# Second mixer: bias and mask summed by an accumulating transfer, scores of positive sign

**Profiler page.** The page is one execution under the profiler, slowest core; times in us unless marked ns, Lnnn a source line. Parts: engine busy times, 40 slices in busy tenths (PEclk is TensorE's granted clock), DMA queues, the critical chain, the costliest instruction groups (busy, mean ns, idle before and its releaser), DMA issues.

```text
span 1370.5 us, 20296 instructions; the slowest of 8 cores (1362.8 to 1370.5 us)
## 1 busy us (share of the span) xinstructions
PE 1262.4 (92%) x8333; PEld 1130.0 (82%) x8333; DVE 605.0 (44%) x1130; ACT 556.4 (41%) x1114; POOL 166.0 (12%) x202
## 2 busy tenths in 40 slices
PE   3799999999989889999999999999789899879997
PEld 2396665778869889999999999998577788769996
DVE  0644544466562762322323221026721433467765
ACT  1544445353454552222222222225432444567665
POOL 1001000100002510000000001002520441110001
PEclk9999999999999999999999999999899999989998
DMA  8815446556533212222222222222253343237774
GB/s 262 263 33 182 155 154 230 194 177 203 171 97 123 78 61 78 77 71 71 76 77 77 74 70 72 81 89 91 67 165 119 122 144 105 110 123 245 247 230 145
DMA packets 49916, 178.47 MB, mean 130 GB/s; under 512 B 5520, under 2 KB 11072, under 8 KB 44448
## 3 DMA queue, kind: packets, MB, share of 16 engines
q1 hardware_dynamic: 38976, 116.65, 26.5%
q0 software_dynamic: 10848, 60.53, 13.6%
HBM read 174.08 MB, written 3.08 MB: 129 GB/s over the span
## 4 chain that ended last, share of the span: by engine, by line
PE 77%; DVE 8%; ACT 4%; DMA 4%; SPq 3%; issue 2%; DVEq 1%; ACTq 0%; POOL 0%; POOLq 0%
PE psum L823 14%; PE psum L824 13%; PE psum L825 13%; PE psum L1286 6%; PE psum L1287 5%; PE psum L888 3%; PE psum L890 3%; PE psum L889 3%; DMA w_raw<-in_w 3%; PE psum L839 3%; SPq L637 2%; DVE w_lo L1795 1%; ACT w_hi L1364 1%; DVE x L2130 1%; DMA ada_first_w<-in_ada 1%
## 5 line engine op out<-in xcount | busy, mean ns | idle before, releaser
L1795 DVE TENSOR_TENSOR w_lo<-w_raw,w_hi 128x1024 fp32r<-128x1024 f32 (+1 forms) x202 | 245.5, 1224 | 362.8 <-ACT w_hi L1364 362.3
L1364 ACT ACTIVATE w_hi<-w_raw 128x1024 fp32r<-128x1024 f32 (+1 forms) x202 | 207.2, 1033 | 47.3 <-DMA w_raw<-in_w 46.7
L823 PE MATMUL psum<-hm_hi,w_hi 128*128 128x320 f32 x704 | 218.4, 310 | 5.1 <-DVE w_lo L1795 3.0
L825 PE MATMUL psum<-hm_hi,w_lo 128*128 128x320 f32 x704 | 217.6, 309 | 0.0
L824 PE MATMUL psum<-hm_lo,w_hi 128*128 128x320 f32 x704 | 217.5, 309 | 0.0
L823 PEld LDWEIGHTS psum<-hm_hi,w_hi 128*128 128x128 f32 x704 | 132.1, 188 | 6.2 <-DVE w_lo L1795 2.8
L824 PEld LDWEIGHTS psum<-hm_lo,w_hi 128*128 128x128 f32 x704 | 132.1, 188 | 0.2
L825 PEld LDWEIGHTS psum<-hm_hi,w_lo 128*128 128x128 f32 x704 | 132.1, 188 | 0.0
L888 PE MATMUL psum<-h_hi,w_hi 128*128 128x320 f32 (+4 forms) x320 | 107.1, 335 | 3.4 <-DVE h_lo L1800 2.1
L823 PE MATMUL psum<-ff_hi,w_hi 128*128 128x320 f32 x352 | 109.3, 311 | 1.0 <-DVE sq_sum L2172 1.0
L2172 DVE TENSOR_TENSOR sq_sum<-rstd,psum 128x640 f32<-128x640 f32 x22 | 18.1, 821 | 206.2 <-PE psum L825 206.1
(11 more groups left out here) (328 smaller groups left out, 2543.3 us busy)
## 6 DMA issues: line engine op xcount, KB each, us to landing
w_raw<-in_w SPq DMA_DIRECT2D x167, 512.0 KB, 4.1
ada_w<-in_ada POOLq DMA_DIRECT2D x40, 1024.0 KB, 6.1
w_raw<-in_w SPq DMA_DIRECT2D x34, 448.0 KB, 3.3
ada_first_w<-in_ada SPq DMA_DIRECT2D x16, 512.0 KB, 11.8
bias_c<-in_relbias POOLq DMA_DIRECT2D x8, 640.0 KB, 4.5
x_in<-in_x SPq DMA_DIRECT2D x4, 1024.0 KB, 19.9
x<-in_x POOLq DMA_DIRECT2D x1, 2560.0 KB, 14.0
cache_ck<-in_cache_ck POOLq DMA_DIRECT2D x8, 256.0 KB, 4.2
```

The lines of the kernel that those rows point to most:

```text
L823: mm(out, tile(w_hi, g, kk), hi, start=first, stop=False)
L825: return mm(out, tile(w_lo, g, kk), hi, start=False, stop=last)
L1364: A(w_hi[t % RING][:, 0:w], w_raw[t % RING][:, 0:w], ACT.Copy).then_inc(S["w_high"], 1)
L1795: V.tensor_tensor(w_lo[t % RING][:, 0:w], w_raw[t % RING][:, 0:w], w_hi[t % RING][:, 0:w].bitcast(F32), ALU.subtract).then_inc(S["w_split" ...
```

**Starting point.**

- time, median of 3 runs: 1373.83 us (1373.2 to 1380.37)
- profiled execution, its own time: 1372.33 us
- its span, slowest core (all: 1362.8 to 1370.5): 1370.5 us
- PE / PEld busy: 1262.4 us (92%) / 1130.0 us (82%)
- DVE / ACT / POOL busy: 605.0 / 556.4 / 166.0 us
- chain that ended last: PE 77%, DVE 8%, ACT 4%, DMA 4%, SPq 3%
- bias loads (640 KB, 8 of them): 4.5 us from issue to landing, median
- GpSimd's subtractions (128x1280, 8 of them): 2957 ns each, median
- granted TensorE clock, mean of the slowest core: 0.974

**Reference program.**

```python
def attend(q, k, v, bias, valid, sinks):
    s = jnp.einsum('bqhgd,bkhd->bhgqk', q, k).astype(jnp.float32) * (d ** -0.5) + bias
    if valid is not None:
        s = jnp.where(valid, s, NEG)
    if sinks is None:
        p = jax.nn.softmax(s, axis=-1)
    ...

def mixer_c(h, j, W, cache):
    q, k, v = jnp.split(h @ W['w_in_c'][j], 3, axis=-1)
    bias_fn = lambda qp, kp: relpos_bias(table, qp, kp)
    ...
```

**Patch.** GpSimd negates the mask once. For each pair it copies the negated mask into the two halves of the bias buffer by two transfers inside the core, waits for them, and issues the load of the bias as a transfer that adds to what stands there. The queries' scale is positive; VectorE adds and takes the maximum, and, after a drain, multiplies the 128x1 maximum by -1; the exponential has scale 1. The quads' bias is loaded as before and no longer negated by GpSimd.

```diff
+            nc.gpsimd.tensor_scalar(mask_c[:, :], mask_c[:, :], -1.0, None, ALU.mult)
+            pool.drain()
 
             def bias_in(p):
                 i = p % 3
                 if p >= 3:
                     pool.wait_ge(S["cs_dve"], 2 * (p - 2))
-                pool.dma_start(bias_c[i][:, :, :], I["relbias"][p]).then_inc(S["bias_raw"], 16)
-                pool.wait_ge(S["bias_raw"], 16 * (p + 1))
-                nc.gpsimd.tensor_tensor(bias_c[i][:, :, :], mask_c[:, :].unsqueeze(1).to_broadcast([128, 2, MAIN]), bias_c[i][:, :, :],
-                                        ALU.subtract).then_inc(S["bias_neg"], 1)
+                for e_ in range(2):
+                    pool.dma_start(bias_c[i][:, e_, :], mask_c[:, :]).then_inc(S["bias_raw"], 16)
+                pool.wait_ge(S["bias_raw"], 32 * (p + 1))
+                pool.dma_start(bias_c[i][:, :, :], I["relbias"][p], accum_op=ALU.add).then_inc(S["bias_sum"], 16)
...
             def quad_bias_in(g):
...
-                pool.wait_ge(S["bias_s_raw"], 64 * (g + 1))
-                nc.gpsimd.tensor_scalar(bias_s[i][:, :], bias_s[i][:, :], -1.0, None, ALU.mult).then_inc(S["bias_s_neg"], 1)
...
-                        last = A(q_c[i % 2][:, :], src[:, 128:256], ACT.Copy, scale=QSCALE)
+                        last = A(q_c[i % 2][:, :], src[:, 128:256], ACT.Copy, scale=CSCALE)
...
-                    A(probs_c[p % 2][:, e_, :], probs_c[p % 2][:, e_, :], ACT.Exp, scale=-1.0, bias=st_c[:, p % 2, e_, 0:1],
+                    A(probs_c[p % 2][:, e_, :], probs_c[p % 2][:, e_, :], ACT.Exp, scale=1.0, bias=st_c[:, p % 2, e_, 0:1],
...
             def c_score(p):
-                dve.wait_ge(S["bias_neg"], p + 1)
+                dve.wait_ge(S["bias_sum"], 16 * (p + 1))
...
-                    V.tensor_tensor_reduce(out=probs_c[p % 2][:, e_, :], in0=ps2(3 + 2 * e_, MAIN), in1=bias_c[p % 3][:, e_, :], scale=1.0, scalar=3.0e38,
-                                           op0=ALU.add, op1=ALU.min, accum_out=st_c[:, p % 2, e_, 0:1]).then_inc(S["cs_dve"], 1)
+                    V.tensor_tensor_reduce(out=probs_c[p % 2][:, e_, :], in0=ps2(3 + 2 * e_, MAIN), in1=bias_c[p % 3][:, e_, :], scale=1.0, scalar=-3.0e38,
+                                           op0=ALU.add, op1=ALU.max, accum_out=st_c[:, p % 2, e_, 0:1])
+                    dve.drain()
+                    V.tensor_scalar(st_c[:, p % 2, e_, 0:1], st_c[:, p % 2, e_, 0:1], -1.0, None, ALU.mult).then_inc(S["cs_dve"], 1)
 
             def s_score(g):
-                dve.wait_ge(S["bias_s_neg"], g + 1)
+                dve.wait_ge(S["bias_s_raw"], 64 * (g + 1))
...
+                                       op0=ALU.add, op1=ALU.max, accum_out=st_s[:, 0:1])
+                dve.drain()
+                V.tensor_scalar(st_s[:, 0:1], st_s[:, 0:1], -1.0, None, ALU.mult).then_inc(S["ss_dve"], 1)
```

More of the change, by code:

```diff
@@ L52 @@
 QSCALE = -(HD ** -0.5)
+CSCALE = HD ** -0.5
 KSCALE = DH_B ** -0.5
@@ L470, in build @@
             mem_out num_pe hn_dve hn_rs hn_ok ht_pe ho_dve stored oh_done ol_done x_loaded
-            bias_raw bias_neg bias_s_raw bias_s_neg cache_in0 cache_in1 cache_in2 cache_in3
+            bias_raw bias_sum bias_s_raw cache_in0 cache_in1 cache_in2 cache_in3
             cs_pe cs_dve cs_exp c_norm ct_pe ct_read co_pe co_hi co_lo cunit_pe cunit_read
@@ L1670, in cunit @@
                             r = slice(64 * e_, 64 * e_ + 64)
-                            A(q_s[r, i, TS * e_:TS * e_ + TS], src[r, 128 - TS:128], ACT.Copy, scale=QSCALE)
-                        last = A(q_c[i % 2][:, :], src[:, 128:256], ACT.Copy, scale=QSCALE)
+                            A(q_s[r, i, TS * e_:TS * e_ + TS], src[r, 128 - TS:128], ACT.Copy, scale=CSCALE)
+                        last = A(q_c[i % 2][:, :], src[:, 128:256], ACT.Copy, scale=CSCALE)
                 last.then_inc(S["cunit_read"], 1)
@@ L1684, in s_score @@
                 act.wait_ge(S["ss_dve"], g + 1)
-                A(probs_s[:, :], probs_s[:, :], ACT.Exp, scale=-1.0, bias=st_s[:, 0:1], accum_out=st_s[:, 1:2]).then_inc(S["ss_exp"], 1)
+                A(probs_s[:, :], probs_s[:, :], ACT.Exp, scale=1.0, bias=st_s[:, 0:1], accum_out=st_s[:, 1:2]).then_inc(S["ss_exp"], 1)
             def c_turn(p):
@@ L2202, in s_score @@
                     dve.wait_ge(S["st_pe"], g)
-                V.tensor_tensor_reduce(out=probs_s[:, :], in0=ps2(quad_bank(g), SKEYS), in1=bias_s[g % 2][:, :], scale=1.0, scalar=3.0e38,
-                                       op0=ALU.add, op1=ALU.min, accum_out=st_s[:, 0:1]).then_inc(S["ss_dve"], 1)
+                V.tensor_tensor_reduce(out=probs_s[:, :], in0=ps2(quad_bank(g), SKEYS), in1=bias_s[g % 2][:, :], scale=1.0, scalar=-3.0e38,
+                                       op0=ALU.add, op1=ALU.max, accum_out=st_s[:, 0:1])
+                dve.drain()
+                V.tensor_scalar(st_s[:, 0:1], st_s[:, 0:1], -1.0, None, ALU.mult).then_inc(S["ss_dve"], 1)
             def c_norm(p):
```

**Forecast.** The prediction took TensorE to bound the kernel. It summed -3.5 (start of the mixer), -1 (clock), -1 (a weight split) and +0.7 (products) to about -5 us: 1369 us, range 1361 to 1382.

**Effect.** Change in run time: +0.73%.

The changed kernel is slower: 1384.55 us (median of 10 runs, 1381.46 to 1390.67) against 1373.86 us, ratio 1.0073, 95% interval 1.0056 to 1.0091. The comparisons leave disturbed executions out, and each kernel is compared with the kernel before on the same chip; so the ratios are what to compare across experiments.

A forecast was written before the change was run, and what follows sets the result against it.

The forecast's parts named there:

- The gain at the start of the mixer: Mixer's start: GpSimd's subtractions gone, about 5 us, less 1.5 for negating the mask: net 3.5 us, 1 more for the clock.
- VectorE's added products: TensorE's three waits for VectorE's quad scores: added drain and 128x1 product lengthen each about 0.25 us, 0.7 us lost.
- The transfers: Bias loads: their own delay costs nothing; beside the weights, GpSimd's earlier finish and added traffic cancel.
- The way to the other side: Accumulating transfer much slower, holding the same DMA engines; two or three weight waits grow by half: about 1385 us, chance 0.22.

**Why the prediction was wrong.**

**The main cause.** About 1369 us were forecast and 1384.55 measured. The bias's new transfers (two copies of the mask, a wait, and an accumulating load) hold the DMA engines longer and later, right where a weight tile is fetched. The split of that tile stands, in VectorE's order, ahead of its work on the quads' scores (the "quads" are four groups of two pairs of heads for the 32 sample frames), and TensorE waits until VectorE has read these scores. It waited 5.2 us for that before and 13.0 us after, in the mean of the cores. That the order is what makes it cost is shown: with six splits moved behind the quads' work, and all transfers as changed, this wait is gone and the kernel took 0.9900 of the time before instead of 1.0073.

The wait is not all of the loss. Call "the later stretch" the time from pair 0's first scores to pair 7's: it lost 13.8 us (165.2 less 151.4). TensorE's idle time in it grew by 9.0 us (10.8 to 19.8): 7.8 for the quads' scores and 2.1 for the low parts of the quads' sums (0.3 to 2.4), ahead of which VectorE's order has the other late splits. And the mean granted clock fell from 0.967 to 0.930; its lost share times the length is 5.0 us before and 11.6 after, so by this estimate some 6.6 us, part of which falls into the idle time. The lower clock comes behind the waits: after the longest one TensorE ran 3 us at 0.50. In the new order the clock is 0.970, with the transfers as changed.

**The gain at the start of the mixer: right.** The forecast was 3.5 us from VectorE's small operations, no longer held up by GpSimd's subtraction (3.53 us for 0.80), 1 us from the clock and perhaps 1 from a weight split. From the norm's sum to the first scores the mean core takes 38.6 us for 44.6: 6.0 us won. TensorE's wait for the input's low part fell from 5.5 to 2.5 us and for weight splits from 2.2 to 0.2 us, while it waited 1.4 us more for the scaled queries; the granted clock rose from 0.886 to 0.906. With the subtraction put back the stretch is 44.2 us. (How much of the weight splits' part is the subtraction's is less sure: two other kernels without it waited 1.2 and 1.4 us there.) The Trainium skill, SBUF — State Buffer, section "Who interferes with whom", states that a VectorE instruction with two inputs from SBUF contends with a GpSimd instruction that reads SBUF, and that the ports they share are an exclusive lock. The trace of the kernel before agrees: one of the small operations took 2.97 us where it takes 0.24 elsewhere, and ended 0.06 us after the subtraction; the one just ahead of it, which also began within the subtraction's record, took its usual 0.38 us.

**VectorE's added products: small, as forecast.** Forecast was 0.25 us on each of three waits, 0.7 us in all. The shortest of the three waits, where no late tile is in the way, went from 1.5 to 1.7 us. With the products and the positive sign alone the kernel took 1.0012 of the time before, interval 0.9997 to 1.0027; the later stretch grew by 1.8 us, which the cores' spread (standard deviations of 1.5 and 1.7 us) does not clearly tell from the forecast.

**The transfers: the step that failed.** The prediction said that most biases are loaded well ahead of their use, "so their own delay costs nothing", and that beside the weights GpSimd's earlier finish and the added traffic would cancel. The first half holds for the bias itself: no wait for it to land shows among VectorE's. The second had no number behind it: the sum had a zero where the later stretch lost 13.8 us. Its parts, taken one at a time:

- The accumulating form costs 5.6 us with the copies there (165.2 less 159.6) and 5.3 without them (160.4 less 155.1). Its 5120-byte packets take 404 ns for 196. The Trainium skill, Collectives: The Full Stack, section "The bandwidth ceiling: the fold count and why AG ≠ RS ≠ AR", says of a collective, ReduceScatter, that it has half of AllGather's bandwidth because each add needs two source reads. The ratio of 2.1 here agrees with the half; the reason is tested by no run here.
- The mask's copies for the last five pairs and the wait for them cost 4.8 us with the accumulating form (165.2 less 160.4) and 4.5 without (159.6 less 155.1). They are extra traffic, and for the pair with the longest wait the bias's own transfer is issued 3.9 us later for them (1105.27 to 1109.12 us in the timeline), so that it meets the weight tile.
- 1.8 us come with the products (153.2 less 151.4), and 1.9 us remain (155.1 less 153.2) between a kernel with plain loads alone (the first three pairs still with copies) and one with plain loads and GpSimd's subtraction. Neither is clear of the cores' spread. My reading of the second is that the subtraction spaced GpSimd's transfers (for this pair the quads' biases were issued 7.7 us behind the bias's load before, and 0.6 us behind it after); this was only argued.

Together 5.5 + 4.7 + 1.8 + 1.9 = 13.9 us (for the first two the mean of both figures; that the parts meet the 13.8 follows from how they were taken), of which the start gives back 6.0: 7.9 us net for the mean core. The mean span went from 1366.7 to 1374.7, 8.0 us. The slowest core decides the time, and there it was 10.9 us in the profiled executions.

**The way to the other side: right time by luck, wrong place.** As the strongest way to be wrong, the prediction had a slow accumulating transfer at about 1385 us, with a chance of 0.22 for a kernel slower by over 0.5%, and this is what came (1384.55). That the transfer is slow and that weight tiles land late for it was right. But it looked for the loss in two or three of TensorE's own waits for weight tiles, and these did not grow: in the later stretch TensorE waited 0.3 us for weight splits before and 0.2 after, in the mean of the cores. So the nearness of the two figures is chance. The row that told where the loss would fall was the one used for the products: TensorE waits for the quads' scores. It was read as a price for VectorE's own work, 0.25 us a time, and not followed one step further back, to the weight tile's split that VectorE does just before each.

**What to carry to other kernels.**

Where an engine works in a fixed order, a transfer can cost through a third party: look at what stands ahead of the operation that the bound engine waits for, and ask what that item waits for. Here moving six splits, of tiles before which three others are used, gained 0.5% before the change and 1.7% after it. In the new order the changed kernel stands at 0.9900 and the one before at 0.9947 of the same time; their intervals overlap (0.9873 to 0.9927 and 0.9913 to 0.9981), so that the change pays in the new order is likely and not shown. When a computation is moved into a transfer, price three things: its own packets (404 ns for 196), the transfers it needs first (here 640 KB of copies and a wait), and who shares the DMA engines at that moment.

**What the runs showed of the hardware that was not expected.**

- An accumulating transfer's 5120-byte packets, from memory onto a buffer in the core, took 404 ns each (median), twice the 196 ns of a plain transfer, on each of the eight cores; GpSimd's issue of it took 0.90 us and not 0.57, and the first packet began about 1.6 us after the issue, against 1.25 with a plain transfer in its place.
- The costs of the accumulating form and of the copies added up almost exactly (5.6 and 4.8 us, together 10.1 of the stretch) though both act through the same waits.
- After a wait of 6.87 us TensorE's next 3 us ran at a granted clock of 0.50, that is at 1.2 GHz, and the eight score matmuls took 2.50 us for 1.35. Over the whole later stretch the clock fell from 0.967 to 0.930 in the mean of the cores, which costs an estimated 6.6 us (lost share of the clock times length) beside 9.0 us more of idle time.
